# Splitting projection weights two chunks ahead instead of one

### Which function is being tuned?

```python
def swiglu(h, w_gate, w_up, w_down):
    return (jax.nn.silu(h @ w_gate) * (h @ w_up)) @ w_down

def adaln_in(s, cvec, norm_g, mod_w, mod_b):
    m = jax.nn.silu(cvec) @ mod_w + mod_b
    shift, scale, gate = jnp.split(m, 3, axis=-1)
    return rmsnorm_2(s, norm_g) * (1.0 + scale) + shift, gate
```

### What was edited?

`ahead` gives the end of the range of chunks that are split when the work on a chunk begins. The range now ends one chunk later: at the start of the work on chunk i, chunk i+2 is split in place of chunk i+1. With three pairs of buffers its pair is the one that chunk i-1 used. The loads, the plan and the number of buffers stay.

```diff
     def ahead(self, name):

-        return self.split_at[self.chunk[name]] + SPLIT_SLOTS - 1
+        return self.split_at[self.chunk[name]] + SPLIT_SLOTS
```

### Where does the old version spend its time?

One profiled execution on the slowest core, in us unless ns is written; L12 is line 12 of the kernel. 1 busy time (PEld: TensorE's weight loads), 2 busy tenths in 40 slices (PEclk: granted clock), 3 DMA queues, 4 the chain that ended last, 5 costly groups with the idle time before them and its releaser, 6 DMA issues.

```text
span 3558.4 us, 37156 instructions
## 1 busy us (share of the span) xinstructions
PE 3233.4 (91%) x15078; PEld 2528.4 (71%) x15078; DVE 1914.8 (54%) x2652; ACT 1194.6 (34%) x1779; POOL 218.6 (6%) x195
## 2 busy tenths in 40 slices
PE   7999998999999899997799999689889898978886
PEld 5787766778776688874367888576568786757674
DVE  5546566554553443445558564435454444457774
ACT  4323344332332232233432222335543232332322
POOL 1000100000010000010010000000001211100001
PEclk9999999999999999998979999899989898979998
DMA  3333222233332232330015453321110000323221
GB/s 114 125 109 116 91 85 79 82 121 107 121 100 87 65 103 81 106 99 18 1 62 182 164 178 129 107 85 54 56 36 1 1 1 27 98 97 103 103 94 72
DMA packets 87025, 307.87 MB, mean 87 GB/s; under 512 B 8743, under 2 KB 22567, under 8 KB 84552
## 3 DMA queue, kind: packets, MB, share of 16 engines
q1 hardware_dynamic: 86856, 305.50, 26.4%
HBM read 290.79 MB, written 14.68 MB: 86 GB/s over the span
## 4 chain that ended last, share of the span: by engine, by line
PE 55%; DVE 9%; ACT 4%; issue 2%; POOL 0%; DMA 0%; POOLq 0%; DVEq 0%; ACTq 0%
PE bank L322 53%; PE bank L325 2%; DVE x_tiles L331 1%; DVE w_lo L331 1%; DVE hy_U L331 1%; ACT h_hi L328 1%; DVE tmp L339 1%; ACT w_hi L328 1%; DVE hy_T L331 1%; DVE rms L345 0%; ACT L328 0%; DVE rstd L345 0%; DVE h_lo L339 0%; ACT square L328 0%; DVE rstd L331 0%
## 5 line engine op out<-in xcount | busy, mean ns | idle before, releaser
L322 PE MATMUL bank<-h_lo,w_hi 128*128 128x512 f32 x2504 | 1042.9, 417 | 135.9 <-DVE w_lo L331 91.3
L322 PE MATMUL bank<-h_hi,w_hi 128*128 128x512 f32 x2504 | 1016.1, 406 | 0.0
L322 PE MATMUL bank<-h_hi,w_lo 128*128 128x512 f32 x2504 | 1014.9, 405 | 0.0
L322 PEld LDWEIGHTS bank<-h_lo,w_hi 128*128 128x128 f32 x2504 | 485.5, 194 | 329.0 <-issue 140.7
L331 DVE TENSOR_TENSOR w_lo<-w_raw,w_hi 128x1024 fp32r<-128x1024 f32 (+1 forms) x426 | 550.4, 1301 | 282.6 <-ACT w_hi L328 274.2
L322 PEld LDWEIGHTS bank<-h_hi,w_lo 128*128 128x128 f32 x2504 | 485.9, 194 | 120.4
L322 PEld LDWEIGHTS bank<-h_hi,w_hi 128*128 128x128 f32 x2504 | 487.4, 195 | 113.7 <-issue 4.1
L328 ACT ACTIVATE w_hi<-w_raw 128x1024 fp32r<-128x1024 f32 (+1 forms) x426 | 458.9, 1093 | 210.2 <-PE bank L322 143.5
L331 DVE TENSOR_TENSOR tmp<-bank,rstd 128x512 f32<-128x512 f32 x96 | 66.2, 690 | 316.8 <-PE bank L322 316.8
L328 ACT ACTIVATE x_tiles<-bank 128x512 f32<-128x512 f32 x204 | 121.6, 597 | 263.2 <-PE bank L322 133.7
L331 POOL TENSOR_TENSOR rms<-rms,square 128x512 f32<-128x512 f32 x63 | 81.3, 1290 | 1734.6 <-ACT square L328 1734.6
(11 more groups left out here) (374 smaller groups left out, 4302.1 us busy)
## 6 DMA issues: line engine op xcount, KB each, us to landing
w_raw<-in_ffn_gate SPq DMA_DIRECT2D x88, 512.0 KB, 4.3
w_raw<-in_ffn_up SPq DMA_DIRECT2D x88, 512.0 KB, 3.7
w_raw<-in_ffn_down SPq DMA_DIRECT2D x64, 704.0 KB, 4.1
w_raw<-in_dft_f SPq DMA_DIRECT2D x24, 512.0 KB, 3.6
w_raw<-in_e_mod SPq DMA_DIRECT2D x24, 512.0 KB, 3.6
w_raw<-in_o_mod SPq DMA_DIRECT2D x24, 512.0 KB, 3.6
w_raw<-in_e_na SPq DMA_DIRECT2D x20, 512.0 KB, 3.6
w_raw<-in_e_dn SPq DMA_DIRECT2D x20, 512.0 KB, 3.6
```

What stands on the lines that cost most here:

```text
L322: return self.issue(lambda e: e.matmul(out, lhs, rhs, start=start, stop=stop, **kw))
```

### How fast was the old version?

| | |
|---|---|
| median of 3 runs | 3559.86 us (3558.38 to 3560.14) |
| profiled execution, its own time | 3560.22 us |
| its span in the profile | 3558.4 us |
| TensorE (PE) busy | 3233.4 us, 91% |
| VectorE (DVE) busy | 1914.8 us, 54% |
| ScalarE (ACT) busy | 1194.6 us, 34% |
| GpSimd (POOL) busy | 218.6 us, 6% |
| mean DMA rate | 87 GB/s |
| mean granted TensorE clock | 0.945 |

### What did the forecast say?

In the last feed-forward stage a per-step loop of load, copy, subtraction and sum was to set the pace, where TensorE's projections had. Sum: 3560 + 125 - 40 = 3645 us, range 3590 to 3700, chance of slower 0.91.

### Did it help?

The edit cost 2.4% of the run time.

The changed kernel takes 3647.16 us as a median of four runs (3643.76 to 3648.41), against 3559.2 us for the kernel before: a ratio of 1.0243, with a 95% interval of 1.0228 to 1.0259. It is slower by 88 us. The forecast was 3645 us.

What follows compares the result with a forecast made beforehand.

Steps and rivals of the forecast that it cites:

- a loop in stage b2: Last feed-forward stage: load, copy, subtraction and sum become one loop per step, where before the loop had two steps.
- One turn of the loop: Last feed-forward stage: about 9.9 us in 16 steps, 8.6 in 24, and an estimated 9.5 in eight down chunks.
- All 48 sums: Last feed-forward stage: the 48 steps with a modulation chunk take 441 us in the loop.
- The loss of b2: Last feed-forward stage: about 135 us lost, less some 10, entered in the sum as 125 us.
- The old pace: Last feed-forward stage before the change: 40 x 6.06 + 8 x 7.9 = 306 us, set by TensorE's projections.
- the 7.9 us for a down chunk: Last feed-forward stage: old time of each of the eight wider down chunks, 7.9 us, within the 306 us.
- the 10 us credited to the longer lead and the start: Last feed-forward stage: some 10 us taken off the 135 us loss for the extra lead and the start.
- The gain outside b2: All other stages: the second chunk of lead attacks TensorE's 120.6 us of waits for low halves; 40 us credited.

### Why was the prediction right?

**The cause of the slowdown, as predicted, is a loop in stage b2, the last feed-forward.** There weight chunks, each split into a high half by a copy on ScalarE and a low half by a subtraction on VectorE, share four raw buffers with 48 modulation chunks that VectorE sums straight from the buffer, and loads issue in plan order. A step is the work on one weight chunk. Splitting the chunk of step p+2 at step p needs a load that is queued behind modulation chunk p+1, which needs the buffer that the sum of p-1 frees; and the sum of p stands behind that split. One step then costs load, copy, subtraction and sum end to end, 9.96 us in the chain of waits, where TensorE's pace before was 6.06. The stage grew from 394.7 to 543.5 us. With one chunk of lead in this stage and two in all others the kernel took 3496.7 us; with two of lead and only the order of the loads changed, so that a weight load waits for the sum one step earlier, 3491.0 us. Both are faster than the kernel before (3559.2), by 1.8 and 1.9%, and the second has the buffers, the bytes and the split depth of the changed kernel.

**One turn of the loop** was forecast at 9.9 us where a modulation chunk is summed against two condition vectors, from a load of 5.0 us that includes its issue, a copy of 1.06, a subtraction of 1.23 and a sum of 2.73. (These parts add up to 10.0.) It measured 9.96 in the chain of waits, and 9.97 in the mean of the sixteen steps with two vectors. Steps with one vector took 8.9 where 8.6 was forecast, and the eight down chunks 9.6 where 9.5 was. All 48 sums, from the first start to the end of the last, were forecast at 441 us; they took 443.5 (1844.0 to 2286.8 + 0.75). The instructions that sum, after:

```profile
L322 PE MATMUL bank<-consts,mod_acc x128: 164/352/373, 1876.2 to 2288.5; 128*128 128x1 f32 x128
L339 DVE SCALAR_TENSOR_TENSOR mod_acc<-w_raw,silu_c,mod_acc x112: 741/747/754, 1844.7 to 2286.8; 128x512 f32<-128x512 f32 x112
L335 DVE TENSOR_SCALAR mod_acc<-w_raw,silu_c x16: 389/478/481, 1844.0 to 2261.4; 128x512 f32<-128x512 f32 x16
```

The Trainium skill ("DMA: Bandwidth & Descriptors", section "Rules for kernel authors") asks to issue a DMA early and to wait for it late, so that its fixed setup cost overlaps with compute. The trace agrees: before, the load issued at 1894.42 us reached its copy 4.9 us later, with a step between, and TensorE waited for nothing that its waits list from 1880 to 2245; after, loads of 4.6 and 4.9 us stood whole in two turns of the chain of waits.

**Two terms were mis-sized and cancelled.** That the forecast came within 2 us is luck in part: the loss and the gain were each too small by about 25 us. The loss of b2 was put at 125 us and measured 148.8. The old pace was taken as 306 us for the 48 steps, and the sums had run in 292.5 (1863.9 to 2155.7 + 0.75). Of that 306, the 7.9 us for a down chunk was given without a row; before, they took 7.55. Of the 10 us credited to the longer lead and the start only 2.2 were there, since what lies ahead of the first sum grew by 4.3 us and what lies behind the last shrank by 6.5. The gain outside b2, from shorter waits for the next split, was put at 40 us and measured 65.3. TensorE's waits for low halves outside b2 fell from 117.1 us (36.0 + 0.5 + 36.9 + 43.7 in four stretches) to 36.5 (15.9 + 17.9 + 2.7), by 80.6, and the gain is about four fifths of that; I had let less than half of the waits count, on the thought that VectorE and ScalarE are behind anyway. That thought held in one stretch: between the context stage and the even layer's product 19.0 us of these waits went, but 11.7 came back as waits for ScalarE and TensorE's busy time grew by 3.8, so that only 3.4 us were gained. In the stretch of the long convolutions the waits for low halves fell by 41.0 us, 15.2 came back as waits for the low half of the spectra, and TensorE's busy time fell by 13.4 (445.45 to 432.10 us, the granted clock 0.90 before and 0.93 after). That makes 39.2, against 37.7 us by which the stretch became shorter.

**Splitting into the pair of buffers that TensorE has just left did not cause the loss.** ScalarE's waits for TensorE ahead of its copies rose from 143.5 to 434.9 us, a conspicuous change in the waits. But only 2.2 us of them lie in b2, and with one chunk of lead in b2 and two elsewhere they stayed at 433.3 us in a kernel 150 us faster.

**The clock in b2 was an effect.** The granted clock was 0.87 in the changed kernel's b2, where TensorE stood idle between chunks, and 0.99 in the same stretch as soon as the order of the loads was changed. With it TensorE's busy time grew (384 to 442 us) in a stage that the loop paces, so part of the 148.8 us looks like slower matmuls: the first row above has 352 ns as the median of a matmul that took 250 ns before. The same row before, and one of TensorE's idle times after (4.43 us ahead of the first matmul of a chunk, in brackets):

```profile
L322 PE MATMUL bank<-consts,mod_acc x128: 164/250/250, 1886.1 to 2165.4; 128*128 128x1 f32 x128
```

```profile
1904.86 0.77 PE L322 MATMUL bank<-h_lo,w_hi 128*128 128x512 f32 x1 [4.43 <-DVE w_lo L331]
```

What stays open: whether two chunks of lead in b2 with the mended order (3491.0 us, 3487.8 to 3498.3) are better than one (3496.7, 3495.2 to 3498.0). The stretch of b2 differs by 4.7 us in the profiles, but the runs overlap. Another pair of split buffers, which would take away the wait for the pair just left, was not tried, nor were more raw buffers.

### What carries over to other kernels?

Before a prefetch is made deeper, follow the load it needs back through the issue queue: if it is queued behind a load whose buffer is freed by work that itself stands behind the prefetch, the depth closes a loop, and every step pays the whole latency. The price of such a loop is the sum of its edges, read from the trace of the kernel before, against the pace of the engine that sets it now; here that gave 441 us for a measured 443.5. Both edges that were cut here opened it again, the order of the queue at the lower price: moving each modulation chunk one weight chunk later turned a loss of 2.4% into a gain of 1.9%, and summing ahead of the subtraction into one of 1.2%.

### What did the runs show of the hardware that was not expected?

After, the median 512 KB load of gate and up weights took 3.6 us from issue to landing; in the loop, issued 0.37 us behind a modulation load of the same size, two of them took 4.57 and 4.88 us. The stage b1, a feed-forward without modulation chunks, separates the two. From 1240 to 1300 us before, each gate load was issued 1.1 us behind an up load; after, the gate and up loads were 3.6 us or more apart. The gate loads, before and then after (number, size, median us to landing):

```profile
w_raw<-in_ffn_gate SPq DMA_DIRECT2D x5, 512.0 KB, 4.5
```

```profile
w_raw<-in_ffn_gate SPq DMA_DIRECT2D x2, 512.0 KB, 3.5
```

The up loads took 3.5 us in both, and the modulation loads of b2 3.6: here the second of two close loads was about 1 us slower, and the first was not. The Trainium skill ("Perfetto Trace Analysis", section "Optimization Strategy") says that a gap that repeats on the engine that should be busy can mean that there is not enough memory for the next tile (number of buffers, tile sizes). This case's gap repeated at every step and looked like that, but it went with the same four buffers in another order: the measurement puts it down to the order in which loads queue for them. Whether more buffers would have closed it too, no run here shows.
